# A fourth buffer of transposed probabilities, and the value products of attention one pair of tiles later

**Profile.** How to read it: one execution, slowest core, us unless ns; L and a number is a source line. 1 busy time by engine, 2 the same in 40 slices (tenths; PEclk the granted TensorE clock), 3 DMA queues, 4 the chain that set the end, 5 groups by cost and what they waited for, 6 DMA issues and landing times.

```text
span 466.3 us, 9279 instructions; the slowest of 8 cores (461.5 to 466.3 us)
## 1 busy us (share of the span) xinstructions
PE 422.9 (91%) x2996; PEld 222.7 (48%) x2996; DVE 316.9 (68%) x515; ACT 248.2 (53%) x385; POOL 98.5 (21%) x195
## 2 busy tenths in 40 slices
PE   0539999899999899999999899999999999999992
PEld 0214464645454355555554344744443455555582
DVE  1327607767766989997337626748866999995477
ACT  0810019542326888887327768131228988885352
POOL 0640001412534022223302000000504122221000
PEclk9978999999999999999999999999999999999998
DMA  7999999999699899999877984173493999999037
GB/s 192 221 163 168 174 184 164 164 168 187 118 147 166 128 200 204 190 174 188 134 134 129 148 147 77 33 192 57 79 162 56 148 209 189 182 203 159 1 115 248
DMA packets 120495, 71.07 MB, mean 152 GB/s; under 512 B 104576, under 2 KB 108672, under 8 KB 118784
## 3 DMA queue, kind: packets, MB, share of 16 engines
q0 software_dynamic: 11760, 32.38, 43.6%
q1 hardware_dynamic: 108256, 38.05, 41.7%
q10 hardware_dynamic: 432, 0.04, 0.1%
HBM read 69.54 MB, written 6.82 MB: 164 GB/s over the span
## 4 chain that ended last, share of the span: by engine, by line
PE 58%; DMA 12%; ACT 12%; issue 6%; SPq 6%; DVE 5%; POOL 0%; ACTq 0%; DVEq 0%; POOLq 0%
PE psS L489 18%; PE psS L673 8%; ACT work L883 7%; SPq L1597 5%; DMA work<-work 5%; PE psO L489 5%; PE psO L660 4%; DMA work<-w_mod 4%; PE psS L567 3%; DMA xT_s<-xT 2%; PE psS L430 2%; PE psS L533 2%; PE psS L613 2%; PE psS L345 2%; DVE xT_s L1266 1%
## 5 line engine op out<-in xcount | busy, mean ns | idle before, releaser
L1220 DVE CUSTOM_DVE_ANT_1 work<-psS,maskb_s 128x1536 f32<-128x1536 f32 x64 | 111.8, 1750 | 13.7 <-PE psS L627 7.2
L489 PE MATMUL psS<-hT,ring 128*128 128x512 bf16 x440 | 102.5, 379 | 3.1 <-DVE work L1191 1.9
L883 ACT ACTIVATE work<-work,lowest 128x1536 bf16<-128x1536 f32 x52 | 81.7, 1572 | 13.3 <-DVE lowest L1220 13.0
L489 PEld LDWEIGHTS psS<-hT,ring 128*128 128x128 bf16 x440 | 42.0, 98 | 52.9 <-issue 5.0
L613 PE MATMUL psS<-knT,qnT 128*128 128x512 bf16 x192 | 51.9, 381 | 0.0
L660 PE MATMUL psO<-work,hT 128*128 128x256 bf16 x384 | 47.1, 272 | 3.3 <-DMA work<-work 3.0
L660 PEld LDWEIGHTS psO<-work,hT 128*128 128x128 bf16 x384 | 36.9, 98 | 16.7 <-issue 8.1
L673 PE MATMUL psS<-mixT,ring 128*128 128x512 bf16 x176 | 39.8, 379 | 0.0
L627 PE MATMUL psS<-krall,qrT 64*128 64x512 bf16 x192 | 34.0, 380 | 3.8 <-DVE lowest L1220 2.7
L840 ACT ACTIVATE mixT<-psS,bias 128x512 bf16<-128x512 f32 x13 | 8.4, 691 | 51.7 <-DVE bias L981 43.5
L1466 POOL TENSOR_TENSOR work<-work,mixT 128x256 f32<-128x256 f32 x32 | 21.5, 671 | 56.3 <-ACT work L890 54.7
(11 more groups left out here) (196 smaller groups left out, 667.9 us busy)
## 6 DMA issues: line engine op xcount, KB each, us to landing
ring<-w_in POOLq DMA_DIRECT2D x9, 1024.0 KB, 11.6
work<-w_mod POOLq DMA_DIRECT2D x27, 256.0 KB, 9.9
xT_s<-xT SPq DMA_DIRECT2D x8, 512.0 KB, 11.5
ring<-w_out POOLq DMA_DIRECT2D x4, 1024.0 KB, 11.2
mslot<-w_mod POOLq DMA_DIRECT2D x13, 256.0 KB, 12.3
ring<-w_in POOLq DMA_DIRECT2D x4, 512.0 KB, 11.5
ckvT_out<-work SPq DMA_DIRECT2D x4, 512.0 KB, 6.4
yT<-xT_s SPq DMA_DIRECT2D x4, 512.0 KB, 3.1
```

What stands on the lines that cost most here:

```text
L489: ins = e.matmul(psG[b], slot[:, k * w + off:k * w + off + 128], hT[:, k, hsl(half)], start=(k == 0), stop=(k == 7))
L883: e.activation(out=prob[u % 5], in_=ssb[u % 2], func=AF.Exp, scale=-1.0, bias=lowest[:, u % 4:u % 4 + 1], accum_out=sums[:, u % 4:u % 4 + ...
L1220: e.tensor_tensor_reduce(out=ssb[u % 2].rearrange("p (a b) -> p a b", a=6), in0=psS[u % 2][:, :].rearrange("p (a b) -> p a b", a=6), in1=m ...
```

**Starting point.**

| what | value |
|---|---|
| median of 3 runs | 468.15 us (466.11 to 468.31) |
| profiled execution, its own time | 467.9 us |
| its span, slowest core (5) | 466.3 us |
| all cores | 461.5 to 466.3 us, granted TensorE clock 0.979 to 0.987 |
| TensorE busy | 422.9 us (91%) |
| VectorE busy | 316.9 us (68%) |
| ScalarE busy | 248.2 us (53%) |
| GpSimd busy | 98.5 us (21%) |
| attention of layer 0, layer 1 | about 150 to 230 us, 357 to 437 us |
| stretch 165 to 185 us | TensorE 19.55, VectorE 18.04, ScalarE 16.39 us busy of 20 |

**Task.**

```python
def mla_attention(q_nope, q_rope, k_nope, k_rope, v):
    ...
        s = (jnp.einsum('bqhd,bkhd->bhqk', qn, k_nope)
             + jnp.einsum('bqhr,bkr->bhqk', qr, k_rope)).astype(jnp.float32) * ATTN_SCALE
        p = jax.nn.softmax(s, axis=-1).astype(v.dtype)
        return jnp.einsum('bhqk,bkhd->bqhd', p, v)

def mixer_layer(x, mod, ...):
    h = rmsnorm(x, g_norm) * (1.0 + scale[:, None]) + shift[:, None]
    u = h @ w_in                       # split into cq, ckv, kr, gates, pool, conv parts
    ...
    q = (rmsnorm(cq, g_q) @ w_uq).reshape(B, L, MLA_HEADS, QK_DIM)
    ...
    kv = (ckv_all @ w_ukv).reshape(B, ckv_all.shape[1], MLA_HEADS, NOPE_DIM + V_DIM)
    attn = mla_attention(q_nope, q_rope, k_nope, kr_all, v)
    ...
    mixed = jnp.concatenate([jax.nn.silu(g_mla) * attn, jax.nn.silu(g_pool) * pool,
                             jax.nn.silu(g_conv) * conv], axis=-1)
    y = x + gate[:, None] * (mixed @ w_out)
```

**Change tried.** The fourth `probT` buffer lies in `wq`, the query projection's weights, which are read no more once the last rotary query product is made. Spread, its copy, gate, value products and finish of pair p come two tiles later; the ones that no longer fit into the sweep stand after its last tile. The transposes of pair p wait for the value products of pair p - 4, and those of pair 3 for the last use of `wq`. The load of the next layer's `wq` also waits for the last value product.

```diff
--- before.py
+++ after.py
@@ -302,6 +302,7 @@
         prob.append(hT[:, :, :].rearrange("p a b -> p (a b)")[:, 6144:7680])
         probT = [work[:, W_CKV + i * 1536:W_CKV + (i + 1) * 1536].bitcast(BF).rearrange("p (k q) -> p k q", k=12)
                  for i in range(3)]
+        probT.append(wq[:, :, :].rearrange("p a b -> p (a b)").rearrange("p (k q) -> p k q", k=12))
         recT = [work[:, W_ROPE + i * 256:W_ROPE + (i + 1) * 256] for i in range(2)]
         gateR = [work[:, W_ROPE + 512 + i * 256:W_ROPE + 512 + (i + 1) * 256] for i in range(2)]
 
@@ -658,7 +659,7 @@
                     for s, v in at("pe", ("v out", l, kt), ("PT", l, 2 * p), ("PT", l, 2 * p + 1), ("recT", l, p)):
                         e.wait_ge(s, v)
                     ins = e.matmul(psG[6 + p % 2][:, 0:256], vtok[:, kt * 512 + h * 128:kt * 512 + (h + 1) * 128],
-                                   probT[p % 3][:, kt, :], start=(kt == 0), stop=(kt == 11))
+                                   probT[p % 4][:, kt, :], start=(kt == 0), stop=(kt == 11))
                 ins.then_inc(sig("pe_o", ("Ofull", l, p)), 1)
 
             def wout(l, half, oc, n):
@@ -708,16 +709,18 @@
 
                     for i in {2: (0, 1), 3: (2, 3), 4: (4, 5), 5: (6,)}.get(s, ()):
                         ramp_piece(l, i)
-                    if s >= 5 and s % 2 == 1:
-                        spread(l, (s - 5) // 2)
+                    if s >= 7 and s % 2 == 1:
+                        spread(l, (s - 7) // 2)
 
                 for s in range(NU):
                     scores(l, s, functools.partial(between, s))
-                    if s >= 6 and s % 2 == 0:
-                        values(l, (s - 6) // 2)
+                    if s >= 8 and s % 2 == 0:
+                        values(l, (s - 8) // 2)
 
 
                 banks.turn = 0
+                values(l, 12)
+                spread(l, 13)
                 wout(l, 0, 0, 6)
                 values(l, 13)
                 spread(l, 14)
@@ -895,8 +898,8 @@
                 e.activation(out=warm[:], in_=epsT[:], func=AF.Exp).then_inc(sig("a_warm", "warm"), 1)
                 for u in range(NU):
                     exps(l, u)
-                    if u >= 3 and u % 2 == 1 and u < NU - 1:
-                        reciprocals(l, (u - 3) // 2)
+                    if u >= 5 and u % 2 == 1:
+                        reciprocals(l, (u - 5) // 2)
                 reciprocals(l, 14)
                 for c in range(2):
                     square(l + 1, c, 0)
@@ -1282,9 +1285,10 @@
                         ramp_pieces_out(l)
                     if u > 2 and u % 2 == 1:
                         reciprocal(l, (u - 3) // 2)
-                    if u >= 6 and u % 2 == 0:
-                        finish(l, (u - 6) // 2)
+                    if u >= 8 and u % 2 == 0:
+                        finish(l, (u - 8) // 2)
                 reciprocal(l, 15)
+                finish(l, 12)
                 residual(l, 0, 0)
                 finish(l, 13)
                 residual(l, 0, 1)
@@ -1421,7 +1425,7 @@
 
             def load_q(l):
                 for name in QUERIES_LAST:
-                    for s, v in at("pool", (name[0], l - 1) + name[1:] if l else None):
+                    for s, v in at("pool", (name[0], l - 1) + name[1:] if l else None, ("Ofull", l - 1, 15) if l else None):
                         e.wait_ge(s, v)
                 e.dma_start(out=wq[:, :, :].rearrange("p k n -> p (k n)"), in_=dr["w_uq"][l]).then_inc(
                     sig("wq", ("wq", l), by=16), 16)
@@ -1541,9 +1545,10 @@
                 for u in range(NU):
                     if u > 2 and u % 2 == 1:
                         split(l, (u - 3) // 2)
-                    if u >= 4 and u % 2 == 0:
-                        gates(l, (u - 4) // 2)
+                    if u >= 6 and u % 2 == 0:
+                        gates(l, (u - 6) // 2)
                 split(l, 15)
+                gates(l, 13)
                 if l + 1 < DEPTH:
                     load_kr(l + 1)
                 gates(l, 14)
@@ -1590,11 +1595,13 @@
                 for u in range(NU):
                     p = u // 2
 
-                    for s, v in at("sp", ("exp", l, u), ("Ofull", l, p - 3) if p > 2 else ("ramp", l, 3 * p - 2) if p else None,
+                    for s, v in at("sp", ("exp", l, u),
+                                   ("Ofull", l, p - 4) if p > 3 else ("qr", l, 3, 1) if p > 2 else
+                                   ("ramp", l, 3 * p - 2) if p else None,
                                    ("ckvo", l, 0),
                                    ("ckvo", l, 1), ("kro", l), ("ckvall", l, 1), ("kr bf", l, 1)):
                         e.wait_ge(s, v)
-                    e.dma_start_transpose(out=probT[p % 3][:, :, (u % 2) * 128:(u % 2) * 128 + 128],
+                    e.dma_start_transpose(out=probT[p % 4][:, :, (u % 2) * 128:(u % 2) * 128 + 128],
                                           in_=prob[u % 5]).then_inc(sig("pt%d" % (u % 5), ("PT", l, u), by=16), 16)
             for q in (0, 2, 3):
                 cols = hsl(0) if q == 0 else slice(q * 256, (q + 1) * 256)
```

**After the run.** The kernel now needs 0.99% more time.

The changed kernel takes 472.54 us (median of 11 runs) against 467.77 us of the kernel before beside it (11 runs as well): a ratio of 1.0099, 95% interval 1.0078 to 1.0119. It is slower by 1%, and the time lies outside the range of the prediction. This ratio and the later ones leave out runs in which one die was disturbed, so they need not equal the ratio of the medians.

A forecast was written before the change was run, and what follows sets the result against it. Four resources were taken as almost level in the sweeps, TensorE making a tile pair every 4.06 us, so only its idle time could be won. Terms -3.3 + 1.5 + 1.0 = -0.8 us took 468.15 to 467.3 us, range 464.3 to 469.8.

The forecast's parts named there:

- The waits of value products for transposes go: In the middle of both attention sweeps, value products stop waiting for transposed probabilities: 3.0 + 0.3 = 3.3 us won.
- The sweep loses at its start: First product a pair later: TensorE has 2.75 us of work against 3.5 us of evictions, losing 0.75 us, 1.5 over two layers.
- The copy of the spread: At the sweep's end, pair 13's copy stands behind the last exponential: charged 0.5 us per layer, 1.0 us in all.
- The queue of transposes has little room: At the sweep's end transposes run back to back, so a sooner product needs a sooner transpose; no separate charge.
- The buffer in the projection weights' place costs nothing: The next layer's load of the weights sharing the fourth buffer waits for the last output product; this should cost nothing.
- a sweep about 62 us: The prediction's length for each of the two attention sweeps on which the change acts.
- The case on the other side: None of the 3.3 us won, start and end charges doubled: 468.15 + 5.0 = 473.2 us; slower by over 0.5% given 0.14.

**Why the prediction was wrong.**

The prediction was 467.3 us, no change within 0.5%, with 469.8 us as the upper end; measured were 472.54 against 467.77 us. What it said, step by step:

- **The waits of value products for transposes go (3.3 us).** Right as far as it goes: on the slowest core they fell to 0.5 us, and in the second sweep none is left on any core. But in the first sweep the late transposes now hold exponentials, which they did not before: 3.0, 2.4 and 0.4 us on three cores.
- **The sweep loses at its start, because the first products come a pair later (0.75 us a sweep).** Right in kind, too small. The step took one pair's shortage of TensorE work; but TensorE now waits on VectorE's evictions (the copies of scores out of PSUM) in later pairs too. In the second sweep of core 5 (TensorE's waits, us, times, longest) before:
```profile
PE psO L660 <- DMA work<-work: 1.8, 4, 0.6
PE psS L627 <- DVE lowest L1220: 1.4, 2, 0.9
```
 and after:
```profile
PE psS L628 <- DVE lowest L1223: 3.3, 8, 0.9
PE psO L661 <- ACT work L893: 0.8, 2, 0.4
PE psS L614 <- DVE lowest L1223: 0.5, 1, 0.5
```
 The waits for VectorE grew by 3.3 + 0.5 - 1.4 = 2.4 us, more than the 1.8 us that the transposes gave up. VectorE has little slack to hand on: in the 20 us that begin 10 us into this sweep it was busy for 18.3 us before and 19.0 after.
- **The copy of the spread (ScalarE's copy of a pair's 1/sum, spread over the partitions) behind the last exponential costs 0.5 us a sweep.** Right in kind, measured 0.8 us, since the pair ahead of it waits for its copy too. With the next layer's loads held back until the last transposes had landed, and one group of projection products put ahead of the pair that waits, one of the two waits went and the ratio to the kernel before came to 1.0011, from 1.0051 with the loads held back alone.
- **The queue of transposes has little room, so the end of the sweep is held by it.** Right: it runs back to back to the end. Though the last exponential ended 1.0 us sooner in the sweep of core 5 (67.5 us after the first score, 68.5 before), its last transpose started 1.6 us later (70.6 against 69.1).
- **The buffer in the projection weights' place costs nothing.** Right within the noise: with the buffer alone the kernel took 467.39 us beside 466.78 us, a ratio of 1.0018 (1.0000 to 1.0036).
- **The step that failed** is one that the sum did not have: the end of the sweep was charged 0.5 us, for the copy alone. It counted TensorE's order and the transposes, and left out what else the end of the sweep lets go. GpSimd loads keys and modulation weights for the next layer behind the last exponential. A pair's products had been moved behind the last scores, so the last exponential ended up to 2.6 us sooner in the sweep and the loads started up to 2.3 us sooner, while the last transposes started later on three cores and gained only 0.6 us on a fourth. So the loads ran on the same DMA engines while the last two transposes were under way. The last one landed after 11.6 us on the slowest core (7.7 us before), and the last value product, which needs it, began after an idle time of 3.7 us.

The prediction also gives a sweep about 62 us; from the first score to the last value product it takes 78 us. No term of the sum hangs on that.

The main cause of the measured outcome, a time 1% longer, is this collision of the next layer's loads with the last transposes of the first sweep; it is about half of the loss. Two kernels show it. With the loads (two of keys, two of modulation weights) held back until the last transposes have landed, and all else as changed, the kernel took 468.72 us, 1.0051 of the kernel before rather than 1.0099. With the same loads issued some 2 us sooner in the kernel before, buffers and products untouched, it took 471.01 us, 1.0081; of its ten executions the fastest alone was traced, and even there the slowest transposes landed in 7.0 to 9.8 us. A third excludes another cause: with the copy of the last spread taken out from behind the squares (ScalarE's first work for the next layer) that wait for the transpose, the kernel took 472.47 us and the product waited 4.2 us for the transpose itself, so the order on ScalarE is not what makes it late.

The other half, 0.5%, goes in the main with the order at the end of the sweeps: with one group of projection products moved there, 0.1% stayed, with an interval that includes none, though the two sweeps themselves became only 0.23% of the time shorter. (In the changed kernel the second sweep takes 78.7 against 77.4 us in the median of the cores.) How much the backlog of transposes adds, which holds exponentials in the first sweep and made one core's sweep 81.0 us even with the loads held back, no run isolates. Nor does one isolate the growing waits for VectorE; they were read from the traces.

The case on the other side that the prediction named, 473.2 us, came near the number by luck: it has none of the 3.3 us won and double charges for the start and the end of the sweeps. In the runs the products' waits for transposes all but went, the changed kernel without the collision was 0.5% slower than the kernel before, and the other half of the loss was the loads, which neither sum has.

**What to carry to other kernels.**

When work is moved from ahead of a semaphore to behind it, list everything that the semaphore releases, on every queue, and not only the engine whose wait is being removed: a prefetch (a load for a later stage) that starts 2 us sooner can land on the transfers that the end of the stage still needs. Hold a prefetch behind the last transfer on the path rather than behind the compute that feeds it, if there is time for it. Compare two executions by times counted from the start of the stage, since the stage itself starts at another time in each. And where the time is that of the slowest core, read the stage on all cores: here the first sweep of four cores of eight was not disturbed, and a single core's trace could have shown either.

**What the runs showed of the hardware.**

- The transposes took 5.1 us for 3250 packets with the DMA engines to themselves, and 11.7 us for 2870 packets beside 0.66 MB of loads; beside the same 0.66 MB on two other cores the last transpose took 9.5 and 10.2 us. One transpose of 128 x 1536 elements landed in 3.6 us at best, 4.1 to 4.6 us in the median of a core, and 13.2 us at worst, when 5 blocks of 256 KB and one of 1 MB were issued around it.
- The slow landing goes with when the loads start, and differs from core to core. In the changed kernel the cached keys were issued 0.39 to 0.97 us after the start of the last transpose but one on cores 1, 3, 5 and 7, whose sweeps grew, and 2.4 to 2.5 us after it on cores 0, 2 and 4, whose did not. Core 6, at 1.6 us, landed in 8.1 us and lost nothing. It is no sharp rule: with the fourth buffer alone one core landed in 8.9 us at a distance of 2.8 us.
- An idle time can cost more than itself. On core 5 of the changed kernel TensorE stood for 3.7 us before 233.0 us, and its granted clock then fell, to 0.54 of full speed (near 1.2 GHz, the lower of its two levels; the other is 2.4) in 234 to 237 us and 0.89 in 237 to 240 us:
```profile
232.00:234.00 2.00, 0.99 (x10) 0.92 (x11) 0.00 (x0) 2.00 (x6) 0.93 (x2) 1.00 0.00 0
234.00:237.00 3.00, 3.00 (x12) 1.23 (x10) 0.42 (x1) 0.94 (x2) 1.88 (x4) 0.54 0.65 107
237.00:240.00 3.00, 3.00 (x14) 1.32 (x13) 0.96 (x2) 0.63 (x1) 0.00 (x0) 0.89 1.17 203
```
 These are stretches with the busy time of TensorE, its weight loads, VectorE, ScalarE and GpSimd, then the clock, the DMA share and GB/s. From the last value product to the first score of the next layer this core took 129.8 us where the undisturbed ones took 128.1: 1.7 us on top of the 5.4 us by which its sweep was longer. Core 1 idled for 2.6 us before its last value product, its clock fell as well (0.60 in 229 to 232 us) and it took 129.7 us. Cores 3 and 7 idled for 1.4 us there, kept their clock and took 128.2 us. The length of the idle time alone does not tell: with the loads held back and the end reordered, one core's clock fell after a wait of 1.3 us, and its stage took 131.5 us.
